# Gate logits of the own rows as 96-row bf16 products of three-part splits, in a hybrid decoder step on eight cores

## What was changed

The three column tiles of `a_lr` are multiplied as soon as their tiles of `nT` are there, in steps 8, 15 and 22 of the list (counted from 0) rather than 20, 21 and 22, and wait only for these tiles. Each result, and the weight `wg` once, is split into three bf16 parts (`split3`), and the parts are copied by DMA onto other partitions (`spread`), so that six of the nine products of parts stand as 96 rows in `W6` and `A6`. The gate logits of the own rows are then one bf16 matmul with 96 rows. The logits of the earlier rows (`logit_pre`) stay in fp32. In the gate steps, the third column tile of each half now comes after the first two of both halves.

```diff
@@ -446,8 +446,10 @@
     tA = Bump(O_AB)
     A = tA("Ao", [128, 2, T], F32, keys=[("A", 0), ("A", 1)])
     B = tA("Bo", [128, 2, T], F32, keys=[("B", 0), ("B", 1)])
-    wg = tA("wg", [32, 1024], F32, key="wg")
-    alr = tA("alro", [32, T], F32, key="alr")
+    W6 = tA("W6", [96, 1024], BF16, key="W6")
+    O_A6 = (tA.off + 63) // 64 * 64
+    A6 = tA("A6", [96, T], BF16)
+    wg = tA("wg", [16, 1024], F32, key="wg")
     rm = tA("rmo", [128, T], BF16, key="rm")
     O_LATE = tA.off
     tL = Bump(O_LATE, O_SMP)
@@ -486,7 +488,35 @@
     KDp = [tP("KDp%d" % i, [128, 512], BF16, key=("KDp", i)) for i in range(2)]
     ones = AT("ones", [128, 513], BF16, O_AB - 1088, key="ones")
     assert O_AB - 1088 >= O_MT[0] + 32768
-    alrp = AT("alrp", [32, TP], F32, O_AB + 4 * T * 4 + 4096, keys=[("alrp", 0), ("alrp", 1)])
+    alrp = AT("alrp", [16, TP], F32, R0, keys=[("alrp", 0), ("alrp", 1)])
+    wsp = [AT("wsp%d" % i, [16, 1024], BF16, O_X0 + D * 4 + 2048 * i, key=("wsp", i)) for i in range(2)]
+    alr = AT("alro", [16, T], F32, O_PU, key="alr")
+    osp = [AT("osp%d" % i, [16, T], BF16, O_PU + 4 * T + 2 * T * i) for i in range(2)]
+    for i_, (t0, tn) in enumerate(NT_ALL):
+        P.reg(("A6", i_), O_A6 + 2 * t0, O_A6 + 2 * (t0 + tn))
+        for q_ in range(2):
+            P.reg(("osp", q_, i_), O_PU + 4 * T + 2 * T * q_ + 2 * t0, O_PU + 4 * T + 2 * T * q_ + 2 * (t0 + tn))
+    assert 8 * T <= 4 * T * 4 - D * 4
+
+    def split3(v, kv, hi, khi, lo, klo, c0, c1):
+        act(hi[0:16, c0:c1], v[0:16, c0:c1], AF.Copy, [kv], [khi])
+        tt(v[0:16, c0:c1], v[0:16, c0:c1], hi[0:16, c0:c1], ALU.subtract, [kv, khi], [kv])
+        cp(lo[0][0:16, c0:c1], v[0:16, c0:c1], [kv], [klo[0]])
+        tt(v[0:16, c0:c1], v[0:16, c0:c1], lo[0][0:16, c0:c1], ALU.subtract, [kv, klo[0]], [kv])
+        cp(lo[1][0:16, c0:c1], v[0:16, c0:c1], [kv], [klo[1]])
+
+    def spread(dst, kd, lo, klo, order, c0, c1):
+        for i_, q_ in enumerate(order):
+            s_, k_ = (dst, kd) if q_ == 0 else (lo[q_ - 1], klo[q_ - 1])
+            dma(dst[16 * (i_ + 1):16 * (i_ + 2), c0:c1], s_[0:16, c0:c1], None, r=[k_], w=[(kd, i_)])
+    W6K = ["W6"] + [("W6", i_) for i_ in range(5)]
+
+    def A6K(i):
+        return [("A6", i)] + [(("A6", i), i_) for i_ in range(5)]
+
+    def nTk(i):
+        t0, tn = NT_ALL[i]
+        return ["nT"] + [("nT", k_) for k_, (a_, n_) in enumerate(TILES_OWN) if a_ < t0 + tn and t0 < a_ + n_]
     xbo = [O_X0, O_AB, O_KDT, O_KDT + 8192, R1]
     xb = [AT("xb%d" % i, [128, D], F32, o, key=("xb", i)) for i, o in enumerate(xbo)]
     xno = [AT("xno%d" % i, [128, D], BF16, R1 + i * D * 2, key=("xno", i)) for i in range(2)]
@@ -703,8 +733,8 @@
                 t0, tn = NT_ALL[i]
                 bank = dbank()
                 c = 2 * h + dk
-                mm(ps[:, bank, 0:tn], wg[0:16, c * 128:(c + 1) * 128], alr[0:16, t0:t0 + tn], True, True,
-                   ["wg", "alr"], [PSB(bank)])
+                mm(ps[:, bank, 0:tn], W6[0:96, c * 128:(c + 1) * 128], A6[0:96, t0:t0 + tn], True, True,
+                   W6K + A6K(i), [PSB(bank)])
                 act(A[:, dk, t0:t0 + tn], ps[:, bank, 0:tn], AF.Exp, [PSB(bank), "bg"], [("A", dk)],
                     scale=-1.0, bias=bg[:, c:c + 1])
             return f
@@ -726,21 +756,33 @@
                 cp(dls[h % 3][:, dk, :], B[:, dk, NPO + 7:T:8], [("B", dk)], [("dls", h % 3)])
             return f
         for dk in range(2):
-            out += [lg(dk, 0), lg(dk, 1), lg(dk, 2), s1(dk)]
+            out += [lg(dk, 0), lg(dk, 1)]
+        for dk in range(2):
+            out += [lg(dk, 2), s1(dk)]
         out += [s2(0), s2(1)]
         return out
 
     def alr_own(i):
         t0, tn = NT_ALL[i]
         bank = dbank()
-        grp(bank, 16, tn, lambda kc: alrw[:, kc, :], lambda kc: nT[:, kc, t0:t0 + tn], 16, ["alrw"] + NTK)
+        grp(bank, 16, tn, lambda kc: alrw[:, kc, :], lambda kc: nT[:, kc, t0:t0 + tn], 16, ["alrw"] + nTk(i))
         cp(alr[0:16, t0:t0 + tn], ps[0:16, bank, 0:tn], [PSB(bank)], ["alr"])
+        split3(alr, "alr", A6, ("A6", i), osp, [("osp", 0, i), ("osp", 1, i)], t0, t0 + tn)
+        spread(A6, ("A6", i), osp, [("osp", 0, i), ("osp", 1, i)], [1, 2, 0, 1, 0], t0, t0 + tn)
 
     msteps = []
     for i_ in range(10):
         msteps.append([lambda i=i_: own2(i, 0)])
         msteps.append([lambda i=i_: own2(i, 1)] + ([lambda i=i_: own1(i + 2)] if i_ + 2 < 10 else []))
-    msteps += [[lambda i=i_: alr_own(i)] for i_ in range(3)] + [[f_] for f_ in gate_steps(0)]
+    base_ = len(msteps)
+    for i_, k_ in ((2, 10), (1, 7), (0, 4)):
+        msteps.insert(base_ - 20 + 2 * k_, [lambda i=i_: alr_own(i)])
+
+    def w_split():
+        split3(wg, "wg", W6, "W6", wsp, [("wsp", 0), ("wsp", 1)], 0, 1024)
+        spread(W6, "W6", wsp, [("wsp", 0), ("wsp", 1)], [0, 0, 1, 1, 2], 0, 1024)
+    msteps[base_ - 11].append(w_split)
+    msteps += [[f_] for f_ in gate_steps(0)]
     for m in range(32):
         dc, kh = m // 2, m % 2
         bank = dbank()
```

## The program it belongs to

```python
n = rmsnorm(x, norm_mix_g)
proj = n @ w_in                                   # (B, L, IN_COLS)
cb, cc, ch, q, k, v, g, a_lr, gate_a, gate_b = jnp.split(proj, SPLIT_POINTS, axis=-1)
...
logit = (a_lr @ w_gate_up + b_gate).astype(jnp.float32)
logg = jax.nn.log_sigmoid(logit) / GATE_TAU       # log alpha, (B, L, H*DK)
o, S = gla_chunked(q * GLA_DK ** -0.5, k, v, logg, gla_prev, chunk)
...
merged = jax.nn.sigmoid(gate_a) * y_a + jax.nn.sigmoid(gate_b) * y_b
h = x + merged @ w_o
```

## Baseline

| | |
|---|---|
| time, median of 3 runs | 2636.92 us (2635.87 to 2638.91) |
| time of the profiled execution | 2635.91 us |
| its span, slowest core (5) | 2634.4 us (cores 2622.6 to 2634.4) |
| TensorE busy | 2556.0 us, 97%, 14552 matmuls |
| VectorE busy | 1021.4 us, 39%, 1994 instructions |
| ScalarE busy | 721.5 us, 27%, 1401 instructions |
| chain of waits that ended last | PE 93%, DVE 2%, ACT 2%, issue 2%, DMA 1% |
| granted TensorE clock, mean | 0.989 of full speed |

### Its profile

One profiled execution on the slowest core, in us unless ns is written; L12 is line 12 of the kernel. 1 busy time (PEld: TensorE's weight loads), 2 busy tenths in 40 slices (PEclk: granted clock), 3 DMA queues, 4 the chain that ended last, 5 costly groups with the idle time before them and its releaser, 6 DMA issues.

```text
span 2634.4 us, 39257 instructions; the slowest of 8 cores (2622.6 to 2634.4 us)
## 1 busy us (share of the span) xinstructions
PE 2556.0 (97%) x14552; PEld 1386.8 (53%) x14552; DVE 1021.4 (39%) x1994; ACT 721.5 (27%) x1401; POOL 150.9 (6%) x289
## 2 busy tenths in 40 slices
PE   4989999999999999999999999999999999999996
PEld 2444555554555555555555446555455545554553
DVE  4463125252545442232222144443244523442356
ACT  3453134343441112221101243331032202330133
POOL 0000000000000000000000000000000000000000
PEclk8999999999999999999999999999999999999998
DMA  7171353635446766676444334443444245332543
GB/s 198 29 187 26 56 108 77 151 82 144 89 99 155 174 161 168 164 165 145 72 68 94 87 56 81 66 73 53 74 79 71 47 72 89 66 67 49 96 83 144
DMA packets 85938, 261.01 MB, mean 99 GB/s; under 512 B 7956, under 2 KB 9620, under 8 KB 82278
## 3 DMA queue, kind: packets, MB, share of 16 engines
q0 software_dynamic: 41040, 148.98, 34.4%
q1 hardware_dynamic: 44712, 109.53, 12.2%
HBM read 361.45 MB, written 45.99 MB: 155 GB/s over the span
## 4 chain that ended last, share of the span: by engine, by line
PE 93%; DVE 2%; ACT 2%; issue 2%; DMA 1%; DVEq 0%; SPq 0%; ACTq 0%
PE ps L335 91%; PE ps L338 1%; DMA a_xb<-xp 1%; DVE a_z L361 0%; ACT a_junk L348 0%; ACT a_Ap L348 0%; ACT a_xno L348 0%; ACT a_xnp L348 0%; DVE a_npT L351 0%; DMA a_xb<-xo 0%; ACT sb_sb_st L348 0%; DVE a_Bp L636 0%; ACT a_S0b L348 0%; SPq L376 0%; DVE a_z L351 0%
## 5 line engine op out<-in xcount | busy, mean ns | idle before, releaser
L335 PE MATMUL ps<-a_nT,ring 128*128 128x385 bf16 (+4 forms) x4224 | 711.2, 328 | 0.3
L335 PE MATMUL ps<-a_n2T,ring 128*128 128x384 bf16 (+1 forms) x4224 | 689.2, 325 | 0.0
L335 PEld LDWEIGHTS ps<-a_nT,ring 128*128 128x128 bf16 x4224 | 414.3, 98 | 288.8 <-issue 6.2
L335 PEld LDWEIGHTS ps<-a_n2T,ring 128*128 128x128 bf16 x4224 | 409.0, 97 | 279.0 <-issue 0.2
L335 PE MATMUL ps<-ring,a_actb 128*128 128x512 bf16 x1584 | 342.5, 379 | 0.0
L376 POOL DMA_DIRECT2D ring<-wflat x284 | 150.0, 529 | 2408.2 <-PE ps L335 1375.8
L335 PEld LDWEIGHTS ps<-ring,a_actb 128*128 128x128 bf16 x1584 | 155.1, 98 | 186.4
L351 DVE TENSOR_TENSOR a_z<-a_z,ps 128x512 f32<-128x512 f32 x180 | 121.9, 687 | 287.0 <-PE ps L335 287.0
L361 DVE SCALAR_TENSOR_TENSOR a_gc<-a_gte,sb_sb_cst,a_gc 128x383 f32<-128x383 f32 (+3 forms) x352 | 182.5, 518 | 37.7 <-DVE a_gc L355 0.9
L355 DVE TENSOR_SCALAR a_gc<-a_gte,sb_sb_cst 128x383 f32<-128x383 f32 (+3 forms) x176 | 64.8, 368 | 333.6 <-ACT a_gte L348 328.9
L348 ACT ACTIVATE a_a_sb<-ps 128x384 bf16<-128x384 f32 x132 | 64.4, 488 | 468.9 <-PE ps L335 468.6
(11 more groups left out here) (138 smaller groups left out, 1772.8 us busy)
## 6 DMA issues: line engine op xcount, KB each, us to landing
ring<-wflat POOLq DMA_DIRECT2D x284, 512.0 KB, 5.8
a_S<-sgla SPq DMA_DIRECT2D x64, 512.0 KB, 5.5
o_glas<-a_S SPq DMA_DIRECT2D x64, 512.0 KB, 3.8
a_xb<-xo SPq DMA_DIRECT2D x9, 1024.0 KB, 6.0
a_z<-xo SPq DMA_DIRECT2D x9, 1024.0 KB, 15.4
y<-a_z SPq DMA_DIRECT2D x18, 512.0 KB, 3.1
a_xb<-xp SPq DMA_DIRECT2D x8, 1024.0 KB, 19.1
o_glap<-a_U SPq DMA_DIRECT2D x4, 512.0 KB, 3.1
```

Source lines behind the costliest of these rows:

```text
L335: P.op("pe", lambda e: e.matmul(out, lhsT=lhsT, rhs=rhs, start=start, stop=stop), reads=r, writes=w)
```

## A guess before measuring

TensorE was taken to set the time where the change acts, except in one short stretch. 2636.9 us less 16.4 for 24 products, plus 0 for moved and added work, gave about 2620.5; predicted 2621 us, range 2614 to 2629.

## On the chip

Faster: a run takes 0.65% less time than it did.

The changed kernel takes 2620.3 us, against 2636.9 us before; the ratio is 0.9935 (95% interval 0.9913 to 0.9958), which is 11 to 23 us. Its profiled execution took 2620.31 us, with a span of 2618.8 us on the slowest core (0); the cores lie between 2607.6 and 2618.8 us, the median at 2613.0 (2629.9 before). Runs in which one half of the chip had a lower granted clock, some per cent slower, are left out of all times and ratios here.

The account below looks back on a forecast made before the run.

Parts of the forecast that it names:

- The rows should cost nothing: Own-row gate logits on TensorE: a product streams columns, so 96 rows in place of 16 add no time.
- head 0's six products: Gate logits among the M groups: as bf16 products they save 4.1 us of the 16.4 us.
- the rest cancel at 9 us each way: Tile stretch and tail of P2: the first grows by 9 us, the second loses as much, about zero.
- the term for added waiting: Tile stretch: both engines need some 52 us; with waits between ScalarE and VectorE it grows by 9 us.
- Moving the products earlier: Two of three low-rank products, 9.3 us, move from the TensorE-bound tail into the tile stretch; net about zero.
- The first reader of the last third: Last third of the low-rank result: five M groups, over 9 us, before its first reader should cover split and spread.
- V-stage term: V stages of heads 1 to 3: bf16 gate logits save 0.685 us each, 12.3 us.
- P2 term: Phase of the M groups: 4.1 us saved on gate logits, moved and added work about zero.

## Afterwards

### Why the prediction was right

**The main cause.** The change saves time because each gate logit of the own rows costs TensorE 0.75 us less, and 18 of the 24 stand in V stages (one per head, around its V groups) where TensorE never waits. Those three stages fell by 4.49, 4.49 and 4.48 us on the median core, 13.5 us, and a fourth V stage without gate logits stayed at 47.82 us. From the first M group to the end the kernel lost 14.0 us, so nearly all of it lies there. The product alone, made bf16 in the kernel before with nothing split, spread or moved, took 0.9938 of the time before (0.9914 to 0.9963), like the whole change (0.9935, 0.9913 to 0.9958); its three V stages gave 10.4 us, and the phase of the M groups with head 0's six products 2.6.

**The products in the V stages.** The forecast took 0.685 us off each, 12.3 us for 18: start to start of the fp32 product less that of a streamed bf16 product. The mechanism held, the size was 0.748 us. The difference lies mainly before the product: the fp32 product of 16 rows also started 0.10 us later behind the V group ahead of it (3.55 us after that group's start instead of 3.45), which a distance measured from its own start does not contain. Part of that is given back where the new order of the gate steps puts other narrow products (16 columns) behind a V group: one of them starts 3.54 us after it. The Trainium skill, "FP8 and Floating Point Precision", section "TensorE Precision Notes", gives true fp32 as four passes through the array; four streamed bf16 products of this case would be an estimated 0.66 us. The trace had 0.85 from start to start and shows two records, so no run here shows the number of passes.

**"The rows should cost nothing".** The forecast said that 96 rows cost no more than 16. They cost less here. With bf16 products of 16 rows the V stages fell by 3.48 us only, with 96 rows by 4.49: 0.17 us for each product. A load of 96-row weights started 0.21 us ahead of its product, under the work before it; a load of 16-row weights started with its product, and the load behind it waited as well. So over a fifth of the saving in the V stages (3.0 of 13.5 us) comes with the 96 rows. (The two kernels differ in the order of the gate steps too; between the same neighbours it was 3.82 against 3.62 us from V group to V group.) The Trainium skill, "TensorE: Matmul & The Clock Gate", section "Step-by-step: what each phase is for", says that weight loads are pulled ahead of matmuls in flight if the row groups don't conflict or the load goes to the background buffer, and that the number of rows does not change the time of a load. The trace agrees on the second (0.09 and 0.10 us), and shows the pulling ahead for 96 rows but not for 16; which of its two conditions failed, no run here shows.

**The two stretches of P2.** P2 is the phase of the 32 M groups; in its first stretch, the tile stretch, the own rows are normalised and transposed between them, and in its tail the gate of head 0 is made. Here the forecast was off: it had head 0's six products save 4.1 us, and the rest cancel at 9 us each way. The tail did what was said, 36.8 to 23.0 us. The tile stretch grew by 13.5 us, not by 9, and P2 lost 0.4 us, not 4.1. The step that failed is the term for added waiting: that stretch was summed as work of two engines, some 52 us each. VectorE got less work than forecast (9.0 us, not 12.2: the weight's four operations took 3.8 us and not 5.8, and a cast of 390 columns 0.35 us and not a copy's 0.54), but what counted was where it stood. The weight's split is one run of four operations, from 178.0 to 182.1 us, in front of the copy that frees a bank for TensorE, which then waited 2.99 us (core 0). Without those four operations the stretch grew by 9.9 us instead of 13.5 and P2 lost 3.9: nearly what had been forecast. So head 0's saving was made, and the weight's split ate most of it. The waits of the two moved products for their tile's copy (5.7 us on one core, the longer of them going back to a load of x) look larger, but they mostly take the place of waits that were there before: they stay when the weight's split is left out (4.4 us on that core), and the stretch then grows by 0.6 us only beyond the 9.3 us of moved work.

**Moving the products earlier.** The forecast called that about zero, and it is: with the low-rank products put back behind the tiles, P2 took 85.5 us instead of 85.7, and the kernel 0.9929 of the time before (0.9905 to 0.9953). The first reader of the last third ran 3.9 us after that third's last copy was issued, without a wait; that step held.

**Why the sum still came out.** 2621 was forecast and 2620.3 measured, by a V-stage term 1.2 us too small and a P2 term 3.7 us too large. These leave 14 of the 16.6 us. The rest lies in P1, the phase ahead of the M groups, where the forecast had nothing and the work is unchanged, so that the total agreed to 1 us is luck. In the two profiled executions the first M group began 5.0 us earlier after the change (medians of the cores; the time goes by the slowest core, so these do not add up exactly). Of these, 4.5 us lie behind the start of one product of P1, the second low-rank product of the earlier rows, and go with the granted clock there (0.54 on core 5 before, 1.00 after). Where that product took 3.61 us, the first M group began 50.5 us after its start; where it took about 5, 51.8; where it took 6.5, 55. This holds on all 40 cores of the five kernels' profiled executions. After the change all eight cores had 3.61 us; before it one had, two had about 5 and five about 6.5. In the three other kernels of the experiments three or four cores of eight had 3.61, with the old layout of the buffers (four) as with the new one (three and four). So nothing shows that the change brought this; whether the layout has a share in it stays open. The interval of the ratio, 11 to 23 us, is wider than what is left.

### What to carry to other kernels

Where a stage has TensorE busy without a gap, price a product by the distance between the neighbours on both sides of it, and its weight load with it: a small fp32 product cost 0.75 us more than a bf16 one of three-part splits. Put the preparing work where TensorE waits for nothing of the engine that does it; a run of four operations in front of an eviction gave back most of what six products had saved. Idle time of TensorE in a stage is not room for more work by itself: 9 us of products moved from a stage bound by TensorE into one where it stood idle for 4.8 us (core 1), and nothing was gained.

### What the hardware showed that was not expected

- A bf16 product of 16 rows between products of 128 rows costs 0.17 us more than one of 96 rows with as many columns: 46.39 against 45.38 us for a V stage with six of them. Its weight load is not hidden, and neither is the load behind it. A load of 128 rows and 16 columns was not hidden either; at which row or column count this turns was not measured.
- After TensorE's wait of 2.99 us in P2 its granted clock over the next 8 us was 0.79 (2.4 GHz for part of it, 1.2 GHz for the rest). What such a wait can cost beyond its length shows in P1: behind the same wait of 2.45 us the 16 products of 512 columns took 6.53 us on core 5 of the kernel before (granted clock 0.54) and 3.61 us on core 5 of the changed one (1.00), and the first M group began 55.1 us after their start before the change and 50.5 us after it. The wait's length alone did not decide which. First before, then after:

```profile
99.09 6.53 PE L335 MATMUL ps<-a_npT,sb_sb_alrw 128*16 128x512 bf16 x16 [2.45 <-DVE a_npT L351]
```

```profile
92.36 3.61 PE L335 MATMUL ps<-a_npT,sb_sb_alrw 128*16 128x512 bf16 x16 [2.45 <-DVE a_npT L351]
```
